# A dilated attention stage reordered by residues and pairs of heads, and stage junctions split by token tile

## The diff under test

In the dilated stage, hT is written with its tokens ordered by residue modulo 4 (RES), so that a tile of 128 tokens holds two residues. Groups 1 and 2 then need only the 128 keys of the query's own tile: a unit has 256 + 128 + 128 score columns and four blocks to transpose. The probabilities are normalised before the transposes, and the weighted sum is computed transposed (v as the stationary operand, 128 columns out), straight into the layout that the output projection reads. The projections are done for a pair of heads at a time, from weight pieces of 128 columns: pair 0 before the loop, and pair p+1 spread over the four units of pair p. Bias windows are loaded per residue by SyncE.

Between stages of the second block, the last sums are finished for token tile 0 and then for tile 1. The squares, post-norm, addition to x and next pre-norm go tile by tile, and the next stage's transposes of tile 0 wait for tile 0 alone. The output is stored by tile.

```diff
-TOEP = 2 * SEQ - 1
-TOEPW = 512
-HANK = 3 * P
+TOEPW = 576
+ROWW = NG * TOEPW
+RES = 4
+STEPS = SEQ // RES
+NBLOCK = 13
+WINDOW = 12
+PAIRS = AH // 2
+KEYS = 2 * SEQ
...
+        def bias_columns():
+            return ((0, slice(0, 448)), (0, slice(448, 896)), (1, slice(896, 1280)), (2, slice(1280, NBLOCK * P)))
+        def window(h, rh):
+            return bass.AP(tensor=scratch.tensor, offset=h * ROWW + rh * P, ap=[[1, STEPS], [P, WINDOW], [1, STEPS]])
...
+            def projected_by_tile(src, first=True, pairs=False):
+                both = [next_slot(), next_slot()]
+                for t in range(NT):
+                    for c, s in enumerate(both):
+                        if t == 0:
+                            pe.wait_ge(w_ready[s], filledw[s].add(16))
+                        wk = w[:, s, :].rearrange("p (k n) -> p k n", k=KD)
+                        for k in range(KD):
+                            if pairs and t == 0 and c == 0 and k >= KD - 2:
+                                pe.wait_ge(outs_taken, k + 1)
+                            ins = nc.tensor.matmul(pb[:, c + 2 * t, :], src[:, k, t * P:(t + 1) * P], wk[:, k, :],
+                                                   start=first and k == 0, stop=k == KD - 1)
+                            if k == 0:
+                                release(ins)
+                        if t == NT - 1:
+                            spent[0] = s
+                    tile_summed(ins)
...
+                def last_downs():
+                    pieces = (NPIECE - 2, NPIECE - 1)
+                    for t in range(NT):
+                        for j in pieces:
+                            s = j % 2
+                            if t == 0:
+                                pe.wait_ge(wd_ready[s], filledwd[s].add(16))
+                                pe.wait_ge(dve_pe, from_dve.add(2))
+                            for m in range(2):
+                                for half in range(2):
+                                    ins = nc.tensor.matmul(pb[:, 2 * t + half, :], ffh[:, s, m, t * P:(t + 1) * P],
+                                                           wd[:, s, m, half * CH:(half + 1) * CH],
+                                                           start=False, stop=j == pieces[1] and m == 1,
+                                                           skip_group_check=True)
+                            if t == NT - 1 and j == pieces[0]:
+                                ins.then_inc(wd_free[s], 1)
+                        tile_summed(ins)
...
-                down(NPIECE - 2, free_w=False)
-                down(NPIECE - 1, free_w=False, last=True)
+                last_downs()
...
-                with turns(pe, NG, {given[0]: 10, given[1]: 10, filledw[0]: 48, filledw[1]: 48}):
-                    for _ in range(4):
-                        chunk_transposed()
-                    for _ in range(2):
-                        chunk_natural(hT, (0, 1))
-                pe.wait_ge(took[0], given[0].at() + 2)
-                pe.wait_ge(took[1], given[1].at() + 2)
-                units = [(h, t) for h in range(AH) for t in range(NT)]
...
+                def keys_queries(ms, wk, last):
+                    for m in ms:
+                        e = m % 2
+                        pe.wait_ge(took[e], given[e].add(1))
+                        o = ring(e)[:, 0:SEQ]
+                        for k in range(KD):
+                            ins = nc.tensor.matmul(o, wk[:, m, k, :], hT[:, k, :], start=k == 0, stop=k == KD - 1)
+                            if k == 0:
+                                release(ins)
+                        ins.then_inc(filled[e], 1)
+                    if last is not None:
+                        spent[0] = last
+                def values(t):
+                    pe.wait_ge(took[t], given[t].add(1))
+                    o = ring(t)[:, 0:NG * P]
+                    for k in range(KD):
+                        ins = nc.tensor.matmul(o, hT[:, k, t * P:(t + 1) * P], wv[:, :, k, :], start=k == 0, stop=k == KD - 1)
+                    ins.then_inc(filled[t], 1)
...
+                def projections(step):
+                    if step == 0:
+                        pe.wait_ge(w_ready[0], filledw[0].add(64))
+                        keys_queries((0, 1, 2), wa, None)
+                    elif step == 1:
+                        keys_queries((3,), wa, 0)
+                        pe.wait_ge(w_ready[1], filledw[1].add(80))
+                        keys_queries((0, 1), wqk, None)
+                        marks.append((given[0].n, given[1].n))
+                    else:
+                        values(step - 2)
+                        if step == 3:
+                            spent[0] = 1
+                            marks.append((given[0].n, given[1].n))
...
                 def scores(u):
-                    h, t = units[u]
+                    h, t = divmod(u, NT)
                     r = slice((h % 2) * ADH, (h % 2 + 1) * ADH)
                     if u >= 2:
                         pe.wait_ge(scores_read, u - 1)
-                    for g in range(NG):
-                        o = pflat[:, (u % 2) * D + g * SEQ:(u % 2) * D + (g + 1) * SEQ]
-                        ins = nc.tensor.matmul(o, qT2[r, g * KD + h // 2, t * P:(t + 1) * P],
-                                               kT2[r, g * KD + h // 2, :], start=True, stop=True)
+                    if u % 4 == 0:
+                        for e in range(2):
+                            pe.wait_ge(took[e], marks[u // 2][e] + 2)
+                    for g, cols, keys in ((0, slice(0, SEQ), slice(0, SEQ)), (1, slice(SEQ, SEQ + P), slice(t * P, (t + 1) * P)),
+                                          (2, slice(SEQ + P, KEYS), slice(t * P, (t + 1) * P))):
+                        ins = nc.tensor.matmul(pb[:, u % 2, cols], qT2[r, g * KD + h // 2, t * P:(t + 1) * P],
+                                               kT2[r, g * KD + h // 2, keys], start=True, stop=True)
                     ins.then_inc(pe_dve, sums.one())
...
+                def weighted(u):
+                    h, t = divmod(u, NT)
+                    pair = u // 4
+                    if u % 4 == 0:
+                        for e in range(2):
+                            pe.wait_ge(took[e], marks[2 * pair + 1][e] + 2)
+                        if pair >= 2:
+                            pe.wait_ge(outs_taken, pair - 1)
+                    pe.wait_ge(took[0], turned[u] + 2)
+                    o = pb[(h % 2) * ADH:(h % 2 + 1) * ADH, 2 + pair % 2, t * P:(t + 1) * P]
+                    for j, (g, kt) in enumerate(((0, 0), (0, 1), (1, t), (2, t))):
+                        ins = nc.tensor.matmul(o, v2[:, kt, g * D + h * ADH:g * D + (h + 1) * ADH],
+                                               pT2[:, j * P:(j + 1) * P], start=j == 0, stop=j == 3)
+                    if u % 4 == 3:
+                        ins.then_inc(outs_summed, 1)
+                turned = []
+                for step in range(4):
+                    projections(step)
                 scores(0)
                 scores(1)
-                for u, (h, t) in enumerate(units):
-                    pe.wait_ge(act_pe, from_act.add(1))
-                    flat = ssc[:, u % 3, :, :].rearrange("p g k -> p (g k)")
-                    transpose_into(0, [flat[:, j * P:(j + 1) * P] for j in range(4)])
-                    transpose_into(1, [flat[:, j * P:(j + 1) * P] for j in range(4, 6)])
-                    if u + 2 < len(units):
+                for u in range(AH * NT):
+                    pe.wait_ge(dve_pe, from_dve.add(1))
+                    transpose_into(0, [ssc[:, u % 3, j * P:(j + 1) * P] for j in range(4)])
+                    turned.append(given[0].n)
+                    if u // 4 + 1 < PAIRS:
+                        projections(u % 4)
+                    if u + 2 < AH * NT:
                         scores(u + 2)
-                    pe.wait_ge(took[0], given[0].at() + 2)
-                    pe.wait_ge(took[1], given[1].at() + 2)
-                    pe.wait_ge(took[1], given[1].add(1))
-                    o = ring(1)
-                    for j in range(6):
-                        g, kt = j // 2, j % 2
-                        ins = nc.tensor.matmul(o[:, 0:ADH], pT2[:, j, :],
-                                               v2[:, kt, g * D + h * ADH:g * D + (h + 1) * ADH],
-                                               start=j == 0, stop=j == 5)
-                    ins.then_inc(filled[1], 1)
-                natural_to_hT(o2)
-                for c in range(2):
-                    ins = chunk_natural(hT, None, banks=(c, 2 + c))
-                ins.then_inc(pe_dve, sums.one())
-                mark.setdefault("sums", []).append(sums.n)
+                    weighted(u)
+                pe.wait_ge(scores_read, AH * NT)
+                projected_by_tile(oT, pairs=True)
...
+            def post_norm(factor, last=False):
+                from_pe.add(2)
```

(159 more changed lines are left out.)

217 lines of the change are left out of this document (114 added, 103 removed).

## The program it belongs to

```python
DILATED_GROUPS = ((128, 1), (512, 4), (2048, 16))   # window, dilation: radius 64 steps
H_A = 16
DH_A = 64
...
def dilated_attention(h, w_in, w_out, rel_bias):
    proj = (h @ w_in).reshape(B, S, N_GROUPS, 3, H_A, DH_A)      # w_in: 1024 x 9216
    outs, lses = [], []
    for g, (window, dilation) in enumerate(DILATED_GROUPS):
        ...
        o, lse = dilated_group(proj[:, :, g, 0], proj[:, :, g, 1], proj[:, :, g, 2],
                               bias_g, dilation, radius)
    wts = jax.nn.softmax(jnp.stack(lses, axis=0), axis=0)
    o = jnp.einsum('gbsh,gbshd->bshd', wts.astype(h.dtype), jnp.stack(outs, axis=0))
    return o.reshape(B, S, D_A) @ w_out
...
        h = swiglu(rms_norm(x, g[0]), ffn_w_gate[i, 0], ffn_w_up[i, 0], ffn_w_down[i, 0])
        x = x + 0.5 * rms_norm(h, g[1])
        hm = rms_norm(x, g[2])
        m = dilated_attention(...)      # i = 0; retention for i = 1
        x = x + rms_norm(m, g[3])
        h = swiglu(rms_norm(x, g[4]), ffn_w_gate[i, 1], ffn_w_up[i, 1], ffn_w_down[i, 1])
        x = x + 0.5 * rms_norm(h, g[5])
```

## The kernel as it stood

| | |
|---|---|
| time, median of 3 runs | 3652.98 us (3652.52 to 3654.5) |
| profiled execution | 3659.9 us, span 3658.1 us |
| granted clock, mean | 0.927 |
| PE busy | 3212.3 us (88%) |
| DVE, ACT, POOL busy | 37%, 16%, 34% |
| DMA | 886.80 MB, mean 242 GB/s |

### Its profile

One profiled execution on the slowest core, in us unless ns is written; L12 is line 12 of the kernel. 1 busy time (PEld: TensorE's weight loads), 2 busy tenths in 40 slices (PEclk: granted clock), 3 DMA queues, 4 the chain that ended last, 5 costly groups with the idle time before them and its releaser, 6 DMA issues.

```text
span 3658.1 us, 30357 instructions
## 1 busy us (share of the span) xinstructions
PE 3212.3 (88%) x10810; PEld 1881.2 (51%) x10810; DVE 1347.0 (37%) x3227; ACT 577.2 (16%) x1359; POOL 1236.2 (34%) x1110
## 2 busy tenths in 40 slices
PE   7678887998889887676899899998998998997898
PEld 4334333443334433222577677786776776443676
DVE  4475756666576755564200100342001001204100
ACT  2122221222222212111100000221000001012000
POOL 1275776777677766777200000000000000200000
PEclk9888999999998999999999999656999999998999
DMA  6699999999999999999645344112444444441452
GB/s 209 246 363 344 404 404 405 356 379 401 404 401 382 406 404 370 361 348 347 230 141 169 120 158 141 55 46 76 154 150 150 138 156 134 148 127 67 140 169 94
DMA packets 361377, 886.80 MB, mean 242 GB/s; under 512 B 28763, under 2 KB 125051, under 8 KB 361132
## 3 DMA queue, kind: packets, MB, share of 16 engines
q0 software_dynamic: 150976, 550.54, 39.0%
q1 hardware_dynamic: 201600, 326.22, 26.1%
q10 hardware_dynamic: 8684, 8.54, 0.8%
HBM read 884.07 MB, written 1.15 MB: 242 GB/s over the span
## 4 chain that ended last, share of the span: by engine, by line
PE 60%; issue 12%; POOL 10%; DMA 9%; DVE 7%; ACT 1%; another core or an unknown queue 1%; DVEq 0%; POOLq 0%; SPq 0%; ACTq 0%
PE pb L820 13%; PE pb L797 11%; PE pb L460 9%; PE pb L479 6%; PE pb L835 6%; DMA arena<-in_peer_v,arena 5%; PE pb L544 5%; POOL arena L2040 5%; POOL arena L2049 4%; DMA arena<-in_peer_u,arena 4%; PE pb L905 2%; PE pb L886 2%; PE pb L493 1%; PE pb L600 1%; DVE arena L1405 1%
## 5 line engine op out<-in xcount | busy, mean ns | idle before, releaser
L797 PE MATMUL pb<-arena,hT 128*128 128x512 f32 x2048 | 990.0, 618 | 206.4 <-DMA arena<-in_peer_v,arena 132.2
L1405 DVE CUSTOM_DVE_ANT_0 arena<-arena,xn 128x1024 f32<-128x1024 f32 x512 | 630.4, 1241 | 451.3 <-DMA arena<-in_peer_u,arena 399.6
L797 PEld LDWEIGHTS pb<-arena,hT 128*128 128x128 f32 x2048 | 376.3, 195 | 751.6 <-issue 697.0
L2040 POOL DMA_INDIRECT arena<-in_peer_u,arena x512 | 578.1, 1129 | 223.0 <-issue 149.7
L2049 POOL DMA_INDIRECT arena<-in_peer_v,arena x512 | 564.4, 1102 | 257.4 <-issue 120.9
L820 PE MATMUL pb<-hT,arena 128*128 128x256 f32 x2816 | 616.8, 380 | 3.5 <-ACT hT L1656 3.5
L2001 POOL TENSOR_TENSOR st<-st,mhalf 128x2 f32<-128x2 f32 (+2 forms) x33 | 28.1, 851 | 1684.3 <-DVE st L1043 1525.0
L820 PEld LDWEIGHTS pb<-hT,arena 128*128 128x128 f32 x2816 | 536.2, 191 | 93.1 <-issue 17.2
L544 PE MATMUL pb<-arena,hT 128*128 128x512 f32 x768 | 362.7, 618 | 20.0 <-ACT arena L1710 8.8
L1453 DVE TENSOR_TENSOR arena<-arena,pb 128x256 f32<-128x256 f32 x88 | 37.1, 421 | 824.9 <-ACT arena L1882 824.9
L835 PE MATMUL pb<-arena 128*128 128x512 f32 x704 | 308.6, 592 | 0.0
(11 more groups left out here) (279 smaller groups left out, 1863.3 us busy)
## 6 DMA issues: line engine op xcount, KB each, us to landing
arena<-in_w_in SPq DMA_DIRECT2D x48, 1024.0 KB
arena<-in_ffn_w_gate SPq DMA_DIRECT2D x44, 1024.0 KB, 7.2
arena<-in_ffn_w_up SPq DMA_DIRECT2D x44, 1024.0 KB, 9.7
arena<-in_ffn_w_down SPq DMA_DIRECT2D x44, 1024.0 KB, 5.1
arena<-in_attn_w_in SPq DMA_DIRECT2D x18, 2048.0 KB, 7.9
arena<-in_peer_w_q SPq DMA_DIRECT2D x32, 1024.0 KB
arena<-in_ret_w_in SPq DMA_DIRECT2D x16, 2048.0 KB, 9.2
arena<-in_w_out SPq DMA_DIRECT2D x16, 1024.0 KB
```

The lines of the kernel that those rows point to most:

```text
L797: ins = nc.tensor.matmul(pb[:, 2 * t + half, :], diag[:, n % DIAGS, :], vrow[:, n % RING, half * CH:(half + 1) * CH], start=n % PICKS == 0 ...
L1405: V.tensor_tensor_reduce(out=row, in0=row, in1=xn[:, n // PICKS % NT, :], scale=1.0, scalar=0.0, op0=ALU.mult, op1=ALU.add, accum_out=hdot ...
L2040: G.indirect_dma_start(out=urow[:, n % RING, :], out_offset=None, in_=table_u, in_offset=bass.IndirectOffsetOnAxis(ap=eid[:, u % 4, k:k + ...
```

## A guess before measuring

TensorE was taken to set the time where the change acts. From 3653 us, 109 for the dilated stage and 24 for junctions and end were subtracted: 3520 us, range 3485 to 3570.

## Measured

The edit saved 4.1% of the run time.

The changed kernel takes 3510.11 us, the median of 8 runs (3505.59 to 3523.69); the kernel before takes 3658.1 us in the 8 runs beside it. The ratio is 0.9593, with a 95% interval of 0.9571 to 0.9615: 148 us, or 4.1%, faster. The forecast was 3520 us in a range of 3485 to 3570.

The account below looks back on a forecast made before the run.

Parts of the forecast that it names:

- the saving in the dilated stage: Dilated stage, projections and loop over 32 units: 349 us against 458, so 109 us saved.
- the rest of the saving: Outside the dilated stage, at the junctions and the end: 24 us saved.
- The clock was ascribed to the strewing: Loop of the dilated stage: units interleaved with projections, three quarters of the work, expected at full clock, about 2.4 us each.
- the last pair: End of the dilated loop: its four units run alone, at about 5.5 us each; 22 us in the sum.
- the rival by which the time would end slower: Interleaved loop: short matmuls keep the clock at 0.50, adding about 286 us, 3806 us; slower was given 0.06.
- a unit at full clock: Dilated loop after the change: about 2.4 us a unit, 28 such units in the sum.
- 4.9 us at half clock: Dilated loop after the change, one unit: scores 2.0, weighting 1.9 and transposes 1.0 us.
- the old unit: Dilated loop before the change: 6.65 us a unit at half clock, for scores, weighting and transposes.
- The sum of the stage: Dilated stage after: 250 + 28 x 2.4 + 22 + 10 for start and latencies = 349 us, against 458.
- Junctions: Five junctions, where PE waits 53.8 us: first tile's chain hides, about 4 us saved each; with the end, 24 us.
- The narrow weight pieces: Weight loads of the dilated stage: 512-byte rows, 4.7 MB a pair in some 41 us, 115 GB/s; no lasting wait expected.

## Afterwards

### Why the prediction was right, and where its reasons were wrong

The time forecast, 3520 us, was 10 us above the measured 3510.11, and the direction and the range held. One of its main reasons didn't, and the closeness is in part luck: the saving in the dilated stage was put 21 us too small, the rest of the saving 6 us too large, and the kernel before was taken at 3653 us where it measured 3658 beside the changed one.

**Main cause.** The dilated stage's loop over heads and token tiles ran at a granted clock of 0.50 (1.2 GHz) in the kernel before and runs at 1.00 in the kernel after, since the weighted sum is now computed with v as the stationary operand: 128 columns stream past 128x64 weights, where 64 columns streamed past 128x128 weights. With the projections all ahead of the loop and the smaller unit kept, turning those two operands round (and placing the output to match) took the stretch of the stage from 370.9 to 412.1 us and the clock from 1.00 back to 0.50. With the new form and TensorE's work of a unit filled up to the old amount, the clock was 1.00 and the stretch 384.7 us, 96.0 us below the 480.7 us of the kernel before. A unit there took 3.76 us; one of about the same work took 6.89 us in the kernel before, and 32 times the difference is 100 us. Each of these is one trace, and the kernel before with nothing but its operands turned round wasn't run.

How much of the stage's 130.2 us is the form's depends on the order in which the steps are taken. Form first: 96.0 us, then 13.8 for the smaller unit, then 20.4 for the strewing. Smaller unit first, at half clock: 68.6 us (480.7 to 412.1), then 41.2 for the form, then 20.4. The first step of either order also holds what came with the new stage and wasn't run alone: outputs that aren't transposed again (5.3 us from the last product to the output projection in the kernel before), the narrower exponential, the narrow weight pieces. What doesn't hang on the order: with TensorE's work of a unit at the old amount, projections strewn, the kernel took 3543.11 us and kept three quarters of the gain.

**The clock was ascribed to the strewing, wrongly.** The prediction said that the units run at full clock because projections are interleaved, and that the last pair, alone, falls to half. The last pair ran at 1.00, at 3.6 us a unit (2382.6 to 2397.1 us) for the 5.5 forecast. With nothing strewn at all, the clock was 0.50 for the first 12 us of the loop or so and then rose to 1.00. What interleaving did was to shorten the fall: in the changed kernel the clock was 0.50 only from about 2091 to 2094 us. Hence the rival by which the time would end slower, short matmuls that hold the clock at 0.50 between projections, was aimed at the wrong property: short matmuls alone don't hold it down. Whether the old form would hold it down with projections strewn between wasn't tried, nor whether the old form would fall from 1.00 without the waits that stand at the start of every loop here.

**What the strewing brings** is 20.4 us of the stretch (350.5 against 370.9), 18 us by the whole times (ratios to before of 0.9593 and 0.9641). It mostly fills gaps: without it PE waited 18.1 us in 29 waits for ScalarE's copy of the transposed probabilities, with it 3.6 us in four. With the unit filled up to the old amount there are hardly such gaps, and the strewing is worth 2.2 us (382.5 against 384.7).

**What the smaller unit brings** at full clock, on TensorE alone, is 32.0 us with strewing (1.0 us a unit) and 13.8 without, where part of it vanishes in the gaps. The forecast of 2.4 us for a unit at full clock came out as 2.5, and that of 4.9 us at half clock as 4.9, in the first units of the run with nothing strewn. For the old unit the forecast gave 6.65 us, but its own terms (6 instructions at 0.488, 12 at 0.236, 6 at 0.248) add up to 7.25; the trace has 6.89 from one unit to the next, for busy times of neighbours overlap. The slip didn't reach the sum, which took the old stage as a whole.

**The sum of the stage** was 349 us after, and the trace has 350.5. Errors hide in it that nearly cancel: the last pair took 14.5 us for 22, the first pair with the start took 44.2 us (2046.64 to 2090.88) for the 41 that the sum holds, and the 28 strewn units with their projections took 291.7 us for 286. The term that was mis-sized is the one before: 458 us, counted from 2065 us, where the windows that had been read begin to show even work. The stage begins at 2043.18 us, and its comparable stretch is 480.7 us. So the saving was put at 109 us and is 130.2. A stage's start is to be read from its first instruction, not from the windows.

**Junctions.** Forecast were 24 us: 4 us at each of five, and the end. PE's waits at the five fell from 53.8 to 33.5 us, 4.1 us each, as forecast. The time fell by less, 18.1 us outside the dilated stage. From the first matmul of a stage to that of the next, the first three SwiGLU stages with their junctions got 4.7, 4.3 and 3.2 us shorter. The output projection and junction of the dilated stage gave 2.4 us, the retention 1.7, the last SwiGLU with the end 1.9. One part was given back in the two mixers: by tile, the output projection needs both slots of weights early, but the second is let go only when it starts. Its second half then waits for the weights, 2.0 us in the dilated stage and 1.9 in the retention. With the junctions alone changed, the second block took 13.4 us less by the traces, and the kernel 7 to 23 us less by the times. The term was somewhat too large, the mechanism right.

**The narrow weight pieces** cost nothing that a PE wait shows in the loop, as was said: 512-byte rows landed in 7.0 us per 512 KB piece (median), and no wait for them stands between 2060 and 2380 us.

The Trainium skill, "TensorE: Matmul & The Clock Gate", section "HAM oscillation — how this bites in real kernels", ties a fall of TensorE's clock in real kernels to gaps in which it idles. The fall at the start of the loop agrees: it follows waits of 0.98 and 2.07 us in the kernel before, and of 3.64 us in the one without strewing. The stay doesn't: the old loop had no gap between matmuls from 2308 to 2500 us (192.00 of 192.00 us busy) and stayed at 0.50. Here the measurement decides.

### What to carry to other kernels

When a loop is busy without a gap at a granted clock of 0.50, read which matmuls stream few columns past large weights, and try turning their operands round so that the long side streams. Here that alone decided whether the clock came back, and the amount of work in the loop didn't. Before strewing independent matmuls through such a loop, count its waits: here the strewing was worth 20.4 us where the waits were 18.1, and 2.2 us where there were hardly any. And take the ends of a stage from its first and last instruction before a sum is made of it.

### What the runs showed of the hardware

- A loop of float32 scores, transposes and products that listed PE as busy throughout fell to 0.50 after the waits at its start and stayed there for its whole length when each product streamed 64 columns past 128x128 weights (the kernel before, the junctions alone, the small unit in the old form). It rose to 1.00 within some 16 us of its fall when each streamed 128 columns past 128x64 weights. It then kept 1.00 even with PE idle for some 18% of the time (16.41 of 20.00 us busy, 2330 to 2350 us of the run without strewing), in waits of 0.46 to 0.85 us.
- With projections of 256 columns past 128x128 weights right behind the fall, 1.00 came back sooner: 0.50 at 2092 to 2094 us and 1.00 from 2096 us, in the changed kernel.
- At half clock, eight product instructions of 64 columns past 128x128 weights took 1.97 us (the small unit in the old form), and eight of 128 columns past 128x64 weights took 1.97 us as well (first units of the run without strewing). The half of the columns bought no time. At full clock eight of 128 columns took 24.9/192 x 8 = 1.04 us.
